# Expert blocks of 128 tokens with one expert each become pairs of 64-token column tiles with an expert of their own; the weights are loaded once per expert

**Trace summary.** How to read it: one execution, slowest core, us unless ns; L and a number is a source line. 1 busy time by engine, 2 the same in 40 slices (tenths; PEclk the granted TensorE clock), 3 DMA queues, 4 the chain that set the end, 5 groups by cost and what they waited for, 6 DMA issues and landing times. The chain is left out here.

```text
span 4316.7 us, 53961 instructions
## 1 busy us (share of the span) xinstructions
PE 3826.5 (89%) x17338; PEld 2826.8 (65%) x17338; DVE 2168.6 (50%) x4780; ACT 1433.8 (33%) x3069; POOL 499.3 (12%) x457
## 2 busy tenths in 40 slices
PE   6999897979679999978998989989996959999990
PEld 4888676868545555546876768868785735555550
DVE  4322314855545555557744333225436755555557
ACT  2222203622233333331212123226574433333334
POOL 0100000000001111114520003320000001111103
PEclk8999998989789999989999999989997969999995
DMA  6443414632189999976537532234455359999988
GB/s 235 157 133 110 157 40 165 192 129 98 47 296 389 390 389 390 388 271 217 179 114 238 173 136 82 73 122 120 124 165 186 113 186 389 391 388 390 389 320 326
DMA packets 652048, 949.09 MB, mean 220 GB/s; under 512 B 32073, under 2 KB 522457, under 8 KB 630917
## 3 DMA queue, kind: packets, MB, share of 16 engines
q1 hardware_dynamic: 596874, 770.89, 51.9%
q0 software_dynamic: 27360, 99.63, 6.0%
q10 hardware_dynamic: 27680, 76.88, 4.5%
HBM read 745.37 MB, written 201.93 MB: 219 GB/s over the span
## 5 line engine op out<-in xcount | busy, mean ns | idle before, releaser
L1549 PE MATMUL ex_gu<-ex_wgu,ex_hT 128*128 128x512 f32 x2016 | 910.6, 595 | 6.9 <-ACT ex_hT L1604 6.9
L1549 PEld LDWEIGHTS ex_gu<-ex_wgu,ex_hT 128*128 128x128 f32 x2016 | 374.8, 191 | 383.6 <-issue 369.3
L1681 DVE TENSOR_TENSOR ex_wds<-ex_wd,ex_wds 128x2048 fp32r<-128x2048 f32 x126 | 288.8, 2292 | 248.1 <-ACT ex_wds L1611 248.1
L1567 PE MATMUL ex_acc<-ex_wds,ex_aT 128*128 128x512 f32 x1512 | 384.7, 403 | 7.7 <-DVE ex_aT L1677 7.7
L2269 PE MATMUL pvo_mm<-pvo_ws,pvo_hT 128*128 128x512 f32 x1536 | 363.1, 396 | 10.5 <-POOL pvo_hT L2428 8.9
L2269 PEld LDWEIGHTS pvo_mm<-pvo_ws,pvo_hT 128*128 128x128 f32 x1536 | 289.4, 190 | 75.2 <-POOL pvo_hT L2428 9.6
L1626 ACT ACTIVATE ex_sg<-ex_gu 128x256 f32<-128x256 f32 x126 | 48.5, 385 | 828.4 <-PE ex_gu L1549 828.4
L1567 PEld LDWEIGHTS ex_acc<-ex_wds,ex_aT 128*128 128x128 f32 x1512 | 277.5, 190 | 65.2 <-DVE ex_aT L1677 8.1
L998 PE MATMUL am_acc<-am_ws,am_yT 128*128 128x512 f32 x1152 | 296.3, 413 | 21.6 <-issue 15.0
L2269 PE MATMUL pk_mm<-pk_ws,pk_hT 128*128 128x512 f32 x1152 | 274.9, 397 | 16.3 <-DVE pk_part L2416 10.9
L2269 PE MATMUL pq_mm<-pq_ws,pq_hT 128*128 128x512 f32 x1152 | 270.0, 395 | 18.6 <-POOL pq_hT L2428 18.6
(11 more groups left out here) (357 smaller groups left out, 5386.3 us busy)
## 6 DMA issues: line engine op xcount, KB each, us to landing
ex_wgu<-in_moe_w_gate_dram SPq DMA_DIRECT2D x126, 1024.0 KB, 9.0
ex_wgu<-in_moe_w_up_dram SPq DMA_DIRECT2D x126, 1024.0 KB, 12.3
ex_wd<-in_moe_w_down_dram SPq DMA_DIRECT2D x126, 1024.0 KB
ybuf_scratch<-ex_y ACTq DMA_DIRECT2D x126, 512.0 KB
pv_m_w<-in_ada_w_dram SPq DMA_DIRECT2D x16, 1536.0 KB
pvo_r_w<-in_ada_w_dram SPq DMA_DIRECT2D x32, 512.0 KB
vo_scratch<-pvo_vo SPq DMA_DIRECT2D x16, 1024.0 KB, 3.9
x_scratch<-am_x SPq DMA_DIRECT2D x32, 512.0 KB, 3.0
```

Of the source, the lines that this page charges most:

```text
L1549: ins = nc.tensor.matmul(gu[j][:, :, :], hT[:, j, k, :], wgu[:, jw, k, :, :], start=(k == 0), stop=(k == KD - 1))
L1567: ins = nc.tensor.matmul(acc[half][:, :], aT[:, hi_a, k, :], wds[:, j, hi_w, k, half * CH:(half + 1) * CH], start=(k == 0 and n == 0), sto ...
L1681: nc.vector.tensor_tensor(wds[:, j, 1, :, :], wd[:, j, :, :], wds[:, j, 0, :, :], ALU.subtract).then_inc(wlo_ready, 1)
```

**Starting point.**

- time, median of 3 runs: 4322.86 us (4321.49 to 4323.8)
- span of the profiled execution: 4316.7 us; what lies around it is not in the trace
- PE busy: 3826.5 us, 89% of the span
- PE weight loads: 2826.8 us, 65%
- DVE / ACT / POOL busy: 2168.6 / 1433.8 / 499.3 us
- gate and up products (L1549): 910.6 us of PE in 2016 records
- down products (L1567): 384.7 us of PE in 1512 records
- DMA: 949.09 MB, mean 220 GB/s

**Task.**

```python
def hier_moe(h, w_r1, b_r1, w_r2, b_r2, w_gate, w_up, w_down):
...
    pcounts = (counts + MOE_BLOCK - 1) // MOE_BLOCK * MOE_BLOCK
    pends = jnp.cumsum(pcounts)
    pstarts = pends - pcounts
    dest = pstarts[se] + (jnp.arange(n_as, dtype=jnp.int32) - starts[se])
...
    def run(args):
        xb, e = args
        return (jax.nn.silu(xb @ w_gate[e]) * (xb @ w_up[e])) @ w_down[e]
```

**Patch.** An expert's rows are rounded up to 64 instead of 128, and at least to 64 (so each expert has a tile). A block of 128 rows is now two tiles of 64 rows, and each tile has its own expert. The largest number of blocks is 48 instead of 63. Every product of gate, up and down is issued twice: for rows 0 to 63 and for rows 64 to 127 of the block, each with 64 columns of the stationary operand and 64 partitions of the PSUM result, all 512 moving columns, and the weights of its own tile's expert. The built program places these two matmuls at columns 0 and 64 of the array (tile size 128 x 64).

Tile 0 reads its weights straight from a ring of four experts (`gu_ring`, `dn_ring`) at an address from a register; for tile 1 DVE copies gate and up (two copies of 2048 elements per partition) and ACT copies down into `gu_own` and `dn_own`, for every block. SP loads each expert once, in order, into place e mod 4: four experts ahead of the routing, each later one when the last block that uses expert e-4 is done. After each expert SP waits for its three transfers and counts up `landed`; PE, ACT and DVE load the number that they need from a table (`owner`) and wait for it. Down is a plain float32 product; the high and low parts go.

```diff
-NB = (2 * S + NE * (P - 1)) // P
-NBP = 64
+TILES = 2
+RB = P // TILES
+RBS = RB.bit_length() - 1
+NB = -(-((2 * S + NE * (RB - 1)) // RB) // TILES)
+NBP = NB
+RING = 4
...
+        def place(eng, b, t):
+            return eng.value_load(owner[0:1, ds(b * TILES + (TILES * NB + t), 1)], min_val=0, max_val=RING - 1)
+
+        def landed_place(eng, b, t):
+            number = eng.value_load(owner[0:1, ds(b * TILES + t, 1)], min_val=1, max_val=NE)
+            r = place(eng, b, t)
+            eng.wait_ge(landed, number)
+            settle(eng, waited)
+            return r
...
-                sp.wait_ge(route.be_ready, 1)
...
+                def land(e):
+                    sp.wait_ge(w_in[e % RING], 48 * (e // RING + 1))
+                    sp.sem_inc(landed, 1)
+
+                for e in range(RING):
+                    gate_up(e)
+                    down(e)
+                for e in range(RING):
+                    land(e)
                 route.sync_dest(sp)
...
+                for e in range(RING, NE):
+                    n = sp.value_load(last[0:1, 0, e - RING:e - RING + 1], min_val=1, max_val=NB)
+                    sp.wait_ge(gu_ready, n)
+                    settle(sp, waited)
+                    gate_up(e)
+                    n = sp.value_load(last[0:1, 1, e - RING:e - RING + 1], min_val=2, max_val=NB + 1)
+                    sp.wait_ge(acc_ready, n)
+                    settle(sp, waited)
+                    down(e)
+                    land(e)
...
-                    for k in range(half * 4, half * 4 + 4):
-                        ins = nc.tensor.matmul(gu[j][:, :, :], hT[:, j, k, :], wgu[:, jw, k, :, :], start=(k == 0), stop=(k == KD - 1))
-                    if half:
-                        ins.then_inc(gu_ready, 1)
+                    pe.wait_ge(gu_copied, b * 2 + (half + 1))
+                    for k in range(half * KH, (half + 1) * KH):
+                        cut = slice(k * 2 * HID, (k + 1) * 2 * HID)
+                        for t in range(TILES):
+                            w = gu_own[:, cut] if t else gu_ring[:, ds(r, 1), cut].rearrange("p o n -> p (o n)")
+                            rows = slice(t * RB, (t + 1) * RB)
+                            ins = nc.tensor.matmul(gu[j][rows, :, :].rearrange("p a n -> p (a n)"), hT[:, j, k, rows], w, start=(k == 0), stop=(k == KD - 1))
+                    ins.then_inc(gu_ready if half else gu_half, 1)
...
                     for half in range(2):
                         for k in range(JH):
-                            for n, (hi_a, hi_w) in enumerate(((0, 0), (0, 1), (1, 0))):
-                                ins = nc.tensor.matmul(acc[half][:, :], aT[:, hi_a, k, :], wds[:, j, hi_w, k, half * CH:(half + 1) * CH],
-                                                       start=(k == 0 and n == 0), stop=(k == JH - 1 and n == 2))
+                            cut = slice(k * D + half * CH, k * D + (half + 1) * CH)
+                            for t in range(TILES):
+                                w = dn_own[:, cut] if t else dn_ring[:, ds(r, 1), cut].rearrange("p o n -> p (o n)")
+                                rows = slice(t * RB, (t + 1) * RB)
+                                ins = nc.tensor.matmul(acc[half][rows, :], aT[:, k, rows], w, start=(k == 0), stop=(k == JH - 1))
...
-                def weights_hi(b, j):
+                def copy_down(b):
+                    r = landed_place(act, b, 1)
+                    act.wait_ge(acc_ready, b + 1)
+                    nc.scalar.activation(dn_own[:, :], dn_ring[:, ds(r, 1), :].rearrange("p o n -> p (o n)"), ACT.Copy).then_inc(dn_copied, 1)
...
+                def copy_gate_up(b, half, r):
+                    if not (isinstance(b, int) and b < 1):
+                        dve.wait_ge(gu_ready if half else gu_half, b)
+                    cut = slice(half * GU // 2, (half + 1) * GU // 2)
+                    nc.vector.tensor_copy(gu_own[:, cut], gu_ring[:, ds(r, 1), cut].rearrange("p o n -> p (o n)")).then_inc(gu_copied, 1)
...
                 def step(b, j, first, last):
                     if not first:
                         turned(b - 1)
+                    if not last:
+                        r = landed_place(dve, b + 1, 1)
+                        copy_gate_up(b + 1, 0, r)
                     dve.wait_ge(sg_ready, b + 1)
                     dve.wait_ge(atp_ready, b)
                     nc.vector.tensor_tensor(a[:, :], sg[:, :], gu[j][:, 1, :], ALU.mult).then_inc(a_ready, 1)
                     if not last:
                         rows(b + 1, 1 - j)
-                    weights_lo(b, j)
+                        copy_gate_up(b + 1, 1, r)
```

More of the change, by code:

```diff
@@ L1298, in scalar @@
                 act.wait_ge(self.be_acc, 1)
-                s.activation(self.be[:, :], self.be_row, ACT.Copy).then_inc(self.be_ready, 1)
+                s.activation(self.owner[:, :], self.owner_row, ACT.Copy).then_inc(self.be_ready, 1)
     def tensor(self, pe):
         t, QN = self.nc.tensor, self.QN
-        pe.wait_ge(self.mats_in, 16)
+        pe.wait_ge(self.mats_in, 32)
         pe.wait_ge(self.both_ready, 1)
@@ L1313, in tensor @@
                 pe.wait_ge(self.bef_ready, 1)
-                t.matmul(self.be_row, self.bef[:, :], self.ident[:, 0:NBP], start=True, stop=True).then_inc(self.be_acc, 1)
+                for n in range(2):
+                    own = t.matmul(self.owner_row[:, n * TILES * NB:(n + 1) * TILES * NB], self.bef[:, n:n + 1], self.ident[:, 0:TILES * NB], start=True, stop=True)
+                own.then_inc(self.be_acc, 1)
         ins.then_inc(self.slot_acc, 1)
@@ L1405, in vector @@
             v.tensor_tensor(oh[j][:, :, :], dest[:, :, :], oh[j][:, :, :], ALU.mult)
[L1406 to L1407 removed]
+        v.tensor_scalar(self.bef[:, 0:1], self.bef[:, 0:1], 1.0, None, ALU.add)
+        v.tensor_reduce(self.bef[:, 1:2], self.let[:, :], AX_X, ALU.add)
+        v.tensor_scalar(self.last[:, 1, :], self.last[:, 0, :], 1.0, None, ALU.add)
+        dve.drain().then_inc(self.bef_ready, 1)
         for j in range(2):
@@ L1498, in _, with down @@
-                for b in range(WB):
-                    step(b, b)
-                route.sync_dest(sp)
-                with sp.Fori(1, NB // WB) as i:
-                    for j in range(WB):
-                        step(i * WB + j, j)
-                for b in range(NB - NB % WB, NB):
-                    step(b, b % WB)
+                        sp.dma_start(gu_ring[:, r, :].rearrange("p (k n h) -> p k n h", n=2, h=HID)[:, :, n, :], views[n][e, :, :, :]).then_inc(w_in[r], 16)
+                def down(e):
+                    r = e % RING
+                    sp.dma_start(dn_ring[:, r, :].rearrange("p (k n) -> p k n", n=D), views[2][e, :, :, :]).then_inc(w_in[r], 16)
@@ L1579, in step @@
                     if not first:
-                        down(b - 1, 1 - j)
+                        down(b - 1)
                 transposes(0, 0)
                 step(0, 0, True, False)
-                with pe.Fori(0, (NB - 2) // WB) as i:
-                    for j in range(WB):
-                        step(i * WB + j + 1, (j + 1) % WB, False, False)
-                for b in range((NB - 2) // WB * WB + 1, NB):
-                    step(b, b % WB, False, b == NB - 1)
+                with pe.Fori(0, (NB - 2) // 2) as i:
+                    for j in range(2):
+                        step(i * 2 + j + 1, (j + 1) % 2, False, False)
+                step(NB - 1, 1, False, True)
                 act_transposes(NB - 1)
-                down(NB - 1, (NB - 1) % 2)
+                down(NB - 1)
             @block.scalar
@@ L1635, in _ @@
                 step(0, 0, True, False)
-                with act.Fori(0, (NB - 3) // 2) as i:
+                with act.Fori(0, (NB - 2) // 2) as i:
                     for j in range(2):
                         step(i * 2 + j + 1, (j + 1) % 2, False, False)
-                step(NB - 2, 1, False, False)
-                step(NB - 1, 0, False, True)
-                store(NB - 1, 0)
-                act.wait_ge(stored[0], 8 * (NB + 1) + 16)
-                act.wait_ge(stored[1], 8 * (NB - 1) + 16)
+                step(NB - 1, 1, False, True)
+                store(NB - 1, 1)
+                for j in range(2):
+                    act.wait_ge(stored[j], 8 * NB + 16)
             @block.vector
```

125 lines of the change are left out of this document (63 added, 62 removed).

**Estimate beforehand.** PE was taken as the bound. Blocks -228, start -12, ring +6 and routing +1 us took the 4316.7 us span to 4083.7; with 6.2 us around it, 4090 us, range 4035 to 4240.

**Outcome.** New time over old: 0.9542, so faster.

The changed kernel takes 4124.56 us (median of 4 runs, 4119.73 to 4126.28), beside 4322.17 us for the kernel before (4316.84 to 4323.8): a ratio of 0.9542, 95% interval 0.9528 to 0.9556. The forecast was 4090 us; the time lies 34.6 us above it, inside the range.

What follows compares the result with a forecast made beforehand.

Steps and rivals of the forecast that it cites:

- What bounds: Kernel before, its blocks: PE waits for nothing and sets the pace, 10.77 us a block, although DMA also looks full.
- Tiles: Gate, up and down: matmuls on different columns run together, as row tiles do in attention; a block takes 11.76 us.
- half slot lost in every group: Gate, up and down: n records take (n + 1) / 2 slots, so 25 slots a block instead of 24.
- Changes of tile shape: Between products and transposes: switching shape costs nothing visible; the Trainium skill's drain, 0.16 us each, would make the sum 4151 us.
- Plain float32 down: Down product: 16 records of 64 rows a block, at 0.429 us each one after the other, priced by pace alone.
- bounds of 11.33 and 12.4: Block time: 11.33 us with no slot lost; 12.4 us with a third broken group and 0.10 us for each of four groups.
- The rival: Gate, up and down: weight loads no longer hide, 0.135 us more per slot, 15.1 us a block, 4408 us; chance 0.08.
- PE's queue, DVE, ACT: Every block: address steps, table loads and weight copies are all hidden behind 11.76 us of PE work, at no cost.
- Ring: Expert loads in serial order: late places make PE wait 6 us in layer 0, none in layer 1.
- Start: Start of each layer: early loads leave quiet queues for the first gather, saving 8 us in layer 0, 4 in layer 1.
- within 5 us of its index copy: Sign in the profile after: the first gather lands this soon, 1 us to issue and 4 us to land.
- What lies around the span: Outside the profiled span: the runs were taken to lie 6.2 us above it.

Runs made afterwards that it cites:

- the experiment: Changed kernel with the first four experts loaded only after the routing, each counted as landed once its own three transfers are in: 4132.62 us, ratio 0.9563.

**Why the prediction was right, and where its sum failed.**

- **What bounds.** Right: PE was the bound, and stayed it at a clock of 1.00. The gain is 15 blocks fewer per layer at a slightly longer block.
- **Tiles.** Column tiles run together, as taken; that was taken over from row tiles, and no row of the kernel before showed it. The half slot lost in every group, (n + 1) / 2, was wrong: 8 and 16 slots, not 8.5 and 16.5. I had drawn it from 1.06 us for 8 records and blamed order for what may have been a change of shape. It made the forecast block 0.43 us too long.
- **Changes of tile shape.** This is the step that failed: "A change of shape costs nothing that can be seen." The four changes cost 0.71 us per block (12.13 - 11.42), 0.18 us each. The rule of the Trainium skill (TensorEngine Tiling (Array Packing), Tiling Modes, Key Properties) was right for this kernel where I set it aside, and the 0.16 us that I had worked out for a drain was near. That the sum by it, 4151 us, still lies 26 us above the result comes mostly from the half slots that it also holds (96 x 0.43 = 41 us); mine lies 35 us below. The step went wrong in the choice of its row. The gates of the earlier trace rows run at 0.231 us per record of 512 columns, the pace of a float32r product, and there a narrow group between full ones costs nothing. But the same trace has a narrow group in plain float32, as the changed products are:

```profile
390.58 0.60 PE L1767 MATMUL pvo_r_acc<-pvo_r_part,pvo_r_ones 128*1 128x128 f32 x4
391.11 5.78 PE L2269 MATMUL pvo_mm<-pvo_ws,pvo_hT 128*128 128x512 f32 x24
396.73 1.05 PE L2257 MATMUL pvo_tp<-pvo_ident,pvo_x 128*128 128x128 f32 x8
```

  Its four records of 128 columns take 391.11 - 390.58 = 0.53 us and not 4 x 0.107 = 0.43, and the 24 full ones behind it 5.62 us and not 24 x 0.2314 = 5.55: some 0.17 us for one visit. Four changes of a block at that price (two visits) would have given 0.34 us, about half of the truth but not zero. At the gates the loads tell the same as the pace: that of the next full-width group starts 0.23 us ahead of its matmul (503.89), not with it:

```profile
503.66 1.34 PEld L391 LDWEIGHTS pqk_mm<-pqk_hT,pqk_ws 128*128 128x128 f32 x6
```

  At the plain float32 visit it is with it: the loads of `pvo_r_acc` start at 390.58 and those of the full group behind it at 391.11, each with its first matmul. Why the gates show nothing is not settled; that it is their type is only argued, and the tile of 8 columns differs too.
- **Plain float32 down.** I had priced it by its columns, 3.43 for 2.87 us. The 0.09 us that it adds to the transposes ahead of it was in no term.
- **These errors together** make 96 x (0.71 + 0.09 - 0.43) = 35.5 of the 38.7 us by which the span was missed. Most of the true cost of the shapes was hidden in the forecast by the slot that is not lost, and that they nearly met was luck; the block of 12.13 us was inside the bounds of 11.33 and 12.4, whose upper end held 0.10 us for each change after all.
- **Weight loads.** The rival did not come. The loads of 64 columns take 137 ns (135 estimated) and lie inside the 0.43 us of a pair. The rule that a load only runs beside a matmul when the row group differs (the Trainium skill, TensorE: Matmul & The Clock Gate, Part 3, The mechanism) did not show here within a tile shape: both tiles' next loads stand beside the running pair. At a change of shape no load ran ahead, by the 0.81 us of the loader's idle time. The rule makes no such difference between the two; the same section also lets a load into a background weight buffer run ahead, which I had not weighed.
- **PE's queue, DVE, ACT.** Costed at nothing, and nothing: without them a block takes 12.13 us all the same. A DVE copy took 1.22 us (1.25 taken), an ACT copy 1.91 (1.93).
- **Ring.** Right in kind and place (a few us in layer 0, none in layer 1), too small in size: 14.6 us for 6, of which some 3.3 are the lower clock behind two waits, for which the sum had no term. The cause is the order of SP's queue: 11.9 us come back when the next expert's gate and up are issued ahead of `land`.
- **Start.** -5.7 us for -11 with the routing. The direction holds, and the cause too (8.1 us by the experiment); the quiet queue's gather takes 3.34 + 5.09 us, where I had taken 1 + 4. The sign "within 5 us of its index copy" did not come true.
- **What lies around the span.** The profiled execution of the changed kernel took 4124.21 us for a span of 4122.4: 1.8 us, not 6.2. The runs of the kernel before that list both show about 2.0 us (4325.79 for 4323.8), so most of the 6.2 was that its profiled execution was a quick one. This took back 4 us of the error, by chance.

**What to carry to other kernels.**

When half-empty blocks can be paired as column tiles with weights of their own, a pair costs what one full-width record costs; issue the two tiles' matmuls alternately, and keep work of the full tile shape in one group, since in float32 each change of shape cost 0.18 us here. When a row is to price a new operation, look for one of the same type and pace too, and if two rows disagree, price by both. A wait of PE can cost more than its length, by the clock behind it. A queue should issue the next transfer ahead of the wait for the landing of the last one.

**What the runs showed of the hardware.**

- Two 128 x 64 column tiles with moving data of their own, 512 float32 columns each, run at 0.43 us per pair, no slower than one full-width record. Both read all 128 partitions of different tensors.
- A matmul of one tile starts beside at most the last four records of the other tile ahead of it in the queue, and then before records of that tile that stand ahead of it (one run; 15.66 us a block for 12.13 when the runs are eight records long).
- A change between 128 x 64 and 128 x 128 tiles costs 0.18 us in float32 (0.35 us for two less, 0.36 us for the two left, against 11.42 us without any), and the weight load of the new shape does not run ahead. Beside float32r gates it showed as nothing.
- A wait of 4.80 us of PE was followed by eight records in 6.01 us instead of 3.60, with plain down in the kernel before and two buffers. The changed kernel shows the same: a wait of 1.94 us, then a stretch at a granted clock of 0.54. So late loads cost more than their wait. Over 200 us of the former kernel the clock (third number from the end) was 0.90, and PE busy 169 us:

```profile
1500.00:1700.00 200.00, 169.44 (x450) 80.72 (x449) 48.21 (x106) 25.70 (x78) 14.87 (x26) 0.90 0.81 286
```
